# Hybrid decoder layer: memory rows first, value and gate columns in 384-wide units over eight banks, rank columns with the gate's second half

## The chip, the cores and the metric

The kernel runs on one core of one Trainium2 chip. The metric is the device time of one execution in microseconds; less is better.

## The reference, cut to what matters

One decoder layer on x (1024 tokens by 1024) and mem (256 rows by 1024), all float32:

```python
u = rms_norm(x, mix_norm)
proj = u @ w_in                                     # 1024 x 2832
q, k, v, g, r, mq = split_cols(proj, [512, 512, 768, 768, 16, 256])
gate_logit = r @ w_gate_up + b_gate                 # rank 16 -> 512
log_decay = log_sigmoid(gate_logit) / 16
o = chunk_gated_linear_attention(q * 128**-0.5, k, v, log_decay)   # 4 heads
mix = rms_norm(o, out_gain) * silu(g)
kv = rms_norm(mem, mem_norm) @ w_mem_kv             # 256 x 512
mem_o = softmax(mq k_mem^T / 8) v_mem               # 4 heads
h = x + concat([mix, mem_o]) @ w_out
h = h + moe(rms_norm(h))                            # 2 of 16 experts for each token
out = rms_norm(h, final_norm)
```

The change concerns only the two norms at the start and the products `u @ w_in` and `mem_n @ w_mem_kv`.

## The kernel before, in words

The program is written by hand, engine by engine, with semaphores. Each engine's instructions run in the order in which they stand, and SP's DMA issues too. There are four stages: norms and projections, the mixing stage (8 token tiles in a software pipeline, L1678 on PE), the expert stage, and the final sum and norm.

**Norms and turning.** `norm_tiles` (L455) walks ten tiles of 128 rows: eight of x, then two of mem. For each tile SP loads 512 KB into one of four buffers (`load_tile`, L525; the gains of both norms are loaded among the first four tiles), ACT squares and sums (`square_tile`, L800), POOL makes the reciprocal root (L656, L657), DVE multiplies by root and gain (`norm_tile`, L1060), and PE transposes the eight 128 x 128 blocks into two of banks 0 to 3 (`transpose_tile`, L1471; the instruction is at L1466). Every operand of the projections is held as two fp32r parts, a high one that ACT writes (`evac_high`, L806) and a low one, the rest, that DVE writes (`evac_low`, L1068). ACT and DVE do tile n - 1's parts after tile n's square and norm. PE then waits for all ten tiles (L1480) before it does any product.

**Units and pieces.** The columns of the weights are taken in units (`UNITS`, L249): memory keys, memory values, the 16 rank columns (loaded 128 wide), memory queries, two of keys, two of queries, three of values, three of gate; 14 units of 256 columns, but for the rank. A unit has two pieces of 4 of the 8 contraction blocks (512 KB). For each piece SP loads it (L544), ACT splits the high part (L828), DVE the low part (L1082), and PE does its products (L1529), three passes for each block: high by high, high by low, low by high. There are two piece buffers; the splits of the next piece stand ahead of the drains of this unit in ACT's and DVE's order.

**Two forms of product.** Keys, queries, rank and memory queries have the weight piece stationary and 512 tokens moving: 12 matmuls into each of banks 4 to 7 for a piece. Values and gate have a tile of x stationary and 256 weight columns moving: two token tiles share a bank, 24 matmuls of 256 columns for each bank and piece. A full bank is drained by ACT (even banks, and all of the gate's with Silu, L854) or DVE (odd banks, L1126) into `activations`.

**Gates.** With every piece of the key and query units PE does one `gate_logits` job (L1489, rank values `rT` moving), which ACT (L838 to L842) and DVE (L1092, L1097) turn into running sums, by way of banks 2 and 3.

**The end of the stage.** SP waits until the last bank is filled, then loads `ffn_gain` (L558) and the output weights (L560). POOL, DVE and PE wait for all drains (L709, L1131, L1539); then DVE clears the state (L1134) and the mixing stage begins.

Of the kernel before, what the change touches and what calls it, by code (L numbers as in the profile page):

```python
# [28 lines left out]
P = 128  # L29
# [26 lines left out]
def hybrid_layer(nc, x, mem, mix_norm, ffn_norm, mem_norm, final_norm, gla_w_in, gla_w_gate_up,  # L56
# [46 lines left out]
    with ExitStack() as ctx:  # L103
# [53 lines left out]
        HK, UNIT = KD // 2, 256  # L157
# [3 lines left out]
        pieces = later("weight_pieces", work_base, 0, [P, 2, 2, HK, UNIT])  # L161
        raw_pieces = work[:, 4096:4096 + 2 * HK * UNIT].rearrange("p (u k n) -> p u k n", u=2, k=HK)
# [9 lines left out]
        x_in = acts[:, 6144:10240].rearrange("p (u n) -> p u n", u=4)  # L172
        x_norm = acts[:, 10240:12288].rearrange("p (u n) -> p u n", u=2)
        junk = acts[:, 12288:16384].rearrange("p (u n) -> p u n", u=4)
# [18 lines left out]
        def cols(bank, n, parts):  # L193
# [8 lines left out]
        x_loaded, sumsq_ready, rstd_ready = sems("x_loaded", 4), sem("sumsq_ready"), sem("rstd_ready")  # L202
# [3 lines left out]
        piece_low, first_piece_used = sems("piece_low", 2), sem("first_piece_used")  # L206
        w_out_loaded = sem("w_out_loaded")
        job_filled, job_drained = sems("job_filled", 4), sems("job_drained", 4)
# [43 lines left out]
        FIRST_VG, ALL_UNITS = len(UNITS), len(UNITS) + 2 * MIX // UNIT  # L252
        FIRST_K = 4
        assert MEMW == N_MEM == UNIT and T == 1024 and HEADS == 4

        def kind_of(n):
            return UNITS[n][0] if isinstance(n, int) and n < FIRST_VG else "vg"

        def banks_of(n):
            return {"mem_k": (0, 1), "mem_v": (2, 3), "rank": (0, 1)}.get(kind_of(n), (0, 1, 2, 3))  # L260

        def fills(n, b):

            if isinstance(n, int):
                return sum(b in banks_of(m) for m in range(n))
            return n - (FIRST_VG - sum(b in banks_of(m) for m in range(FIRST_VG)))

        def next_piece(n, kh):

            return (n, 1) if kh == 0 else (n + 1, 0)  # L270

        def gate_at(n, kh):

            m = (n - FIRST_K) * 2 + kh if isinstance(n, int) else -1
            return m if 0 <= m < len(GATE_JOBS) else None
# [3 lines left out]
        def all_units(eng, unit):  # L279
            for n in range(ALL_UNITS):  # L280
                unit(n)

        def is_gate(n):
            return n >= FIRST_VG + MIX // UNIT

        def unit_result(n, b):

            bank, kind = psum[4 + b], kind_of(n)
            g, half = b // 2, slice(b % 2 * 512, b % 2 * 512 + 512)
            if kind == "mem_k":  # L290
                return mem_kT[:, b, :], bank[:, 0:N_MEM], M_SCALE
            if kind == "mem_v":
                return mem_v[:, b - 2, :], bank[:, 0:MEMW], 1.0
            if kind == "rank":
                return rT[:, half], bank[0:RANK, :], 1.0
            if kind == "mem_q":
                return mqT[:, g, half], bank[:, :], 1.0
            if kind in ("k", "q"):
                head = n % 2 * 2 + g
                at = (K_AT if kind == "k" else Q_AT) + head * P  # L300
                return blocks[:, b % 2 * 4:b % 2 * 4 + 4, at:at + P], cols(4 + b, 512, 4), 1.0 if kind == "k" else Q_SCALE
            at = (n - FIRST_VG) * UNIT
            return blocks[:, 2 * b:2 * b + 2, at:at + UNIT], cols(4 + b, 512, 2), 1.0
# [149 lines left out]
        assert TILES % 4 == 0 and MTILES == 2  # L453

        def norm_tiles(step):  # L455
            def all_tiles(eng):
                for u in range(4):
                    step(0, u)
                with eng.Fori(1, TILES // 4) as g:
                    for u in range(4):  # L460
                        step(g, u)
                for u in range(MTILES):
                    step(TILES // 4, u)
            return all_tiles

        def is_mem(g):
            return isinstance(g, int) and g == TILES // 4

        def tile_before(g, u):
            return (g, u - 1) if u > 0 else (g - 1, 3)  # L470

        def transposed_tile(g, u):

            if is_mem(g):
                return memT[:, :, :, u * P:(u + 1) * P]
            return xT[:, :, :, at_tile(g * 4 + u)]
# [47 lines left out]
        def _(sp):  # L524
            def load_tile(g, u):  # L525
                n = g * 4 + u
                hold(sp, norm_ready, n - 3)
                src = mem[0, u * P:(u + 1) * P, :] if is_mem(g) else x[0, at_tile(n), :]
                sp.dma_start(x_in[:, u, :], src).then_inc(x_loaded[u], 16)
                if is_zero(g) and u == 0:  # L530
                    sp.dma_start(mix_gain, mix_norm[0:1, :].partition_broadcast(P).rearrange("p a n -> p (a n)")).then_inc(mix_gain_loaded, 16)
                if is_zero(g) and u == 3:
                    sp.dma_start(mem_gain, mem_norm[0:1, :].partition_broadcast(P).rearrange("p a n -> p (a n)")).then_inc(mem_gain_loaded, 16)

            def load_unit_piece(n, kh):
                rows_k = slice(kh * HK, (kh + 1) * HK)
                hold(sp, piece_low[kh], n)
                if kind_of(n) != "vg":
                    _, src, at, width = UNITS[n]
                    cols_n = slice(at, at + width)  # L540
                else:
                    src, width, at = w_in, UNIT, (n - FIRST_VG) * UNIT + 2 * KEY
                    cols_n = slice(at, at + UNIT)
                sp.dma_start(raw_pieces[:, kh, :, 0:width], src[:, rows_k, cols_n]).then_inc(piece_loaded[kh], 16)  # L544


            norm_tiles(load_tile)(sp)

            def load_unit(n):
                for kh in range(2):  # L550
                    load_unit_piece(n, kh)

            all_units(sp, load_unit)


            for b in range(4):
                sp.wait_ge(job_filled[b], fills(ALL_UNITS, b))
# [77 lines left out]
        def _(pool):  # L635
# [24 lines left out]
            def tile_norm(g, u):  # L660
                pool.wait_ge(sumsq_ready, g * 4 + (u + 1))
                rms(rstd[:, u:u + 1], meansq[:, u:u + 1], sumsq[:, u:u + 1], 1).then_inc(rstd_ready, 1)

            for u in range(4):
                tile_norm(0, u)
            with pool.Fori(1, TILES // 4) as g:
                c.enter(g - 1, 4)
                c.mark()
                for u in range(4):
# [1154 lines left out]
```

## Time and profile before

| | |
|---|---|
| median of 3 runs | 944.29 us (938.02 to 946.72) |
| the profiled execution | 944.61 us, of which the span of the profile is 942.9 us |
| PE busy | 820.1 us (87%), 4502 matmuls |
| DVE, ACT, POOL busy | 455.1 (48%), 368.6 (39%), 208.3 us (22%) |
| share of the chain that ended last | PE 74%, DMA 11%, DVE 6% |
| mean granted TensorE clock | 0.93 of full speed |

The span runs from the first to the last instruction; 1.7 us of the execution lie around it. A matmul's duration runs until its result is written and overlaps the next one's, so the cost of one in a dense stretch is the distance from start to start: busy time of the group divided by the count.

### The profile page before, as it was taken

How to read it: one execution, taken by the hardware profiler on the slowest of the kernel's cores; microseconds unless marked ns; L12 is line 12 of the kernel's file. 1: busy time of each engine (PE TensorE's matmuls, PEld its weight loads, DVE VectorE, ACT ScalarE, POOL GpSimd, SP SyncE). 2: the span in 40 equal slices, each digit the busy share in tenths (PEclk: the TensorE clock that was granted, in tenths of full speed). 3: DMA queues.
4: the chain of work that ended last, by engine and by line, in shares of the span. 5: the costliest groups of instructions: out<-in, count | busy, mean ns of one | idle time of the engine just before them, and what ended most of it. 6: DMA issues, size and time to landing. Idle time of an engine off the chain costs nothing.

```text
span 942.9 us, 13868 instructions
## 1 busy us (share of the span) xinstructions
PE 820.1 (87%) x4502; PEld 674.7 (72%) x4503; DVE 455.1 (48%) x717; ACT 368.6 (39%) x593; POOL 208.3 (22%) x317
## 2 busy tenths in 40 slices
PE   4799999999999787999999999982999999999700
PEld 3687777899999787676775786541788888878600
DVE  5633233311111154545545545167497589665257
ACT  6522444411121253233242233140585488663211
POOL 2600000000000243323424432000231223121084
PEclk9999999999999956999999999895899999999955
DMA  7441111111110240030251241237699889966286
GB/s 245 118 112 45 44 45 41 33 54 53 46 45 1 89 180 0 1 112 23 90 198 75 86 158 55 103 131 252 217 384 345 310 305 402 403 240 261 111 304 252
DMA packets 64240, 140.76 MB, mean 149 GB/s; under 512 B 3713, under 2 KB 26273, under 8 KB 64193
## 3 DMA queue, kind: packets, MB, share of 16 engines
q1 hardware_dynamic: 54064, 104.87, 32.0%
q0 software_dynamic: 6528, 22.16, 7.0%
q10 hardware_dynamic: 3600, 13.11, 3.4%
q8 instruction: 30, 0.49, 0.2%
q14 instruction: 18, 0.14, 0.0%
HBM read 106.56 MB, written 33.55 MB: 149 GB/s over the span
## 4 chain that ended last, share of the span: by engine, by line
PE 74%; DMA 11%; DVE 6%; POOL 3%; issue 3%; ACT 2%; SPq 0%; DVEq 0%; POOLq 0%; ACTq 0%
PE bank L1529 29%; PE bank L1665 11%; PE bank L1758 10%; PE bank L1466 6%; DMA staging<-in_w_up 5%; PE bank L1556 5%; PE bank L1779 4%; DMA region_a<-in_x 2%; DMA activations<-y_rows,region_a 1%; PE bank L1624 1%; PE bank L1573 1%; POOL activations L781 1%; PE bank L1574 1%; PE bank L1645 1%; PE bank L1593 1%
## 5 line engine op out<-in xcount | busy, mean ns | idle before, releaser
L1758 PE MATMUL bank<-weight_parts,rowsT_parts 128*128 (+1 forms) x576 | 144.4, 400 | 2.4 <-DVE rowsT_parts L1397 1.4
L1529 PEld LDWEIGHTS bank<-weight_pieces,xT_parts 128*128 128x128 f32 x1152 | 138.4, 192 | 0.1
L1529 PE MATMUL bank<-weight_pieces,xT_parts 128*128 128x256 f32 x1152 | 138.4, 283 | 0.0
L1758 PEld LDWEIGHTS bank<-weight_parts,rowsT_parts 128*128 128x128 f32 x576 | 107.7, 191 | 25.8 <-issue 2.1
L1665 PE MATMUL bank<-weight_ring,region_a 128*128 128x512 f32 x256 | 121.8, 608 | 1.8 <-DVE region_a L1252 1.0
L1529 PE MATMUL bank<-xT_parts,weight_pieces 128*128 128x512 f32 x528 | 122.2, 391 | 0.0
L1529 PEld LDWEIGHTS bank<-xT_parts,weight_pieces 128*128 128x128 f32 x528 | 98.4, 188 | 26.2 <-issue 6.1
L726 POOL TENSOR_TENSOR work<-activations 128x256 f32<-128x256 f32 x56 | 39.6, 708 | 322.5 <-ACT activations L854 275.2
L1392 DVE TENSOR_TENSOR weight_parts<-staging,weight_parts x43 | 98.3, 2285 | 18.4 <-ACT weight_parts L975 17.3
L1082 DVE TENSOR_TENSOR weight_pieces<-work,weight_pieces 128x1024 fp32r<-128x1024 f32 (+1 forms) x28 | 33.2, 1187 | 117.9 <-ACT weight_pieces L828 117.9
L1556 PEld LDWEIGHTS bank<-work 128*128 128x128 f32 x384 | 56.5, 220 | 42.2 <-DVE work L1147 23.9
L975 ACT ACTIVATE weight_parts<-staging x43 | 82.6, 1920 | 5.9 <-issue 3.5
L1556 PE MATMUL bank<-work 128*128 128x64 f32 x384 | 57.7, 301 | 22.8 <-DVE work L1147 22.7
L1665 PEld LDWEIGHTS bank<-weight_ring,region_a 128*128 128x128 f32 x256 | 46.1, 193 | 43.0 <-issue 41.4
L828 ACT ACTIVATE weight_pieces<-work 128x1024 fp32r<-128x1024 f32 (+1 forms) x28 | 28.7, 1027 | 116.5 <-PE bank L1529 110.2
L1779 PE MATMUL bank<-weight_parts,hidT_parts 128*128 (+1 forms) x288 | 69.8, 391 | 2.0 <-DVE hidT_parts L1402 2.0
L1779 PEld LDWEIGHTS bank<-weight_parts,hidT_parts 128*128 128x128 f32 x288 | 53.8, 188 | 14.4 <-DVE hidT_parts L1402 2.3
L760 POOL COPY region_a<-region_a 128x1 int32 (+1 forms) x24 | 24.2, 1010 | 159.3 <-PE bank L1466 159.3
L876 ACT ACTIVATE work<-work 128x512 f32<-128x512 f32 x64 | 38.9, 628 | 43.7 <-POOL work L727 43.6
L1147 DVE TENSOR_TENSOR work<-activations,work 128x512 f32<-128x512 f32 x48 | 34.5, 718 | 31.5 <-ACT work L876 31.5
L656 POOL TENSOR_TENSOR stat<-stat,eps 128x1 f32<-128x1 f32 (+1 forms) x26 | 5.0, 193 | 182.8 <-ACT region_a L888 88.6
L727 POOL TENSOR_TENSOR work<-activations 128x256 f32<-128x256 f32 x56 | 42.3, 756 | 0.0
(225 smaller groups left out, 1078.2 us busy)
## 6 DMA issues: line engine op xcount, KB each, us to landing
staging<-in_w_up SPq DMA_DIRECT2D x28, 1024.0 KB, 9.4
staging<-in_w_down SPq DMA_DIRECT2D x15, 1024.0 KB, 10.1
work<-in_gla_w_in SPq DMA_DIRECT2D x22, 512.0 KB, 3.6
y_rows<-zeros SPq DMA_DIRECT2D x8, 1024.0 KB, 7.7
y_rows<-region_a ACTq DMA_DIRECT2D x12, 512.0 KB, 7.1
y_rows<-work ACTq DMA_DIRECT2D x12, 512.0 KB, 5.9
activations<-in_x SPq DMA_DIRECT2D x8, 512.0 KB, 4.8
weight_ring<-in_w_out SPq DMA_DIRECT2D x2, 2048.0 KB, 12.4
```

The source lines that it names most:

```text
L726: pool.tensor_tensor(fh[:, :, 0, :], mid, bh[:, :, 0, :], ALU.subtract)
L727: pool.tensor_tensor(fh[:, :, 1, :], bh[:, :, 1, :], mid, ALU.subtract).then_inc(arg_ready, 1)
L876: act.activation(fac[:, n % 3, :], fac[:, n % 3, :], ACT.Exp, scale=GATE_SCALE).then_inc(exp_ready, 1)
L975: act.activation(slot_of(p, 0, slice(0, PIECE), e), raw_of(p, e), ACT.Copy).then_inc(part_high[p], 1)
L1147: dve.tensor_tensor(level_op[:, g % 2, :].rearrange("p (r x s) -> p r x s", x=2, s=s), keys_and_queries(t, s), fac[:, n % 3, :].rearrange( ...
L1392: dve.tensor_tensor(slot_of(p, 1, share, e), raw_of(p, e), slot_of(p, 0, share, e).bitcast(f32), ALU.subtract).then_inc(part_low[p], 1)
L1466: ins = pe.transpose(dst, src, ident[:, :])
L1529: ins = pe.matmul(o, stationary(a, k), moving(c, k), start=(kh == 0 and e == 0 and k == 0 and a + c == 0), stop=(kh == 1 and e == len(part ...
L1556: ins = pe.matmul(to, op[:, h, :], later_half, start=True, stop=True)
L1665: ins = pe.matmul(psum[bank][:, :], catT[:, t % 2, k, :], w_out_half[n][:, k, :], start=(k == 0), stop=(k == KD - 1))
L1758: ins = pe.matmul(psum[2 + 4 * u][:, :], rowsT[u][:, a, p * KD // 2 + k, :], slot_of(p, b, slice(k * 2 * FF, (k + 1) * 2 * FF), e), start= ...
L1779: ins = pe.matmul(psum[4 + n][:, :], hidT[:, u, a, k, :], slot_of(2, b, slice(k * D + n * 512, k * D + n * 512 + 512), e), start=(k == 0 a ...
```

## The change

The ten tiles are taken memory first, and written out instead of looped, with six input buffers instead of four. Pieces 0 to 3 (both memory units) are loaded, split and multiplied between the norms (`FIRST_PIECES`), and piece 4, the first of the gate's second half, between and behind the last four. Values and gate become four units of 384 columns with four pieces of 2 blocks each; each token tile has a bank of its own, so a piece is 6 matmuls into each of eight banks. The gate's second half comes before the memory queries and carries the 16 rank columns (400 moving columns); the rank unit is gone. Its 16 columns a tile are copied out, transposed by PE while the memory queries run, and copied to `rT` by DVE. The gate's first half and the two halves of the values come last. One semaphore counts filled banks, one for each of ACT and DVE counts drains.

```diff
-        UNITS = [("mem_k", w_kv, 0, MEMW), ("mem_v", w_kv, MEMW, MEMW), ("rank", w_in, 2 * KEY + 2 * MIX, P),
-                 ("mem_q", w_in, 2 * KEY + 2 * MIX + RANK, MEMW), ("k", w_in, KEY, UNIT), ("k", w_in, KEY + UNIT, UNIT),
-                 ("q", w_in, 0, UNIT), ("q", w_in, UNIT, UNIT)]
+        UNITS = ["mem_k", "mem_v", "g2", "mem_q", "k0", "k1", "q0", "q1", "g1", "v1", "v2"]
+        SOURCE = {... "g2": (w_in, G_COL + HALF_MIX, HALF_MIX + RANK), ...
+                  "g1": (w_in, G_COL, HALF_MIX), "v1": (w_in, V_COL, HALF_MIX), "v2": (w_in, V_COL + HALF_MIX, HALF_MIX)}
+        PIECES = [(unit, k, 2 if unit in BY_TILE else 4) for unit in UNITS for k in range(0, KD, 2 if unit in BY_TILE else 4)]
+        def banks_of(unit):
+            if unit in BY_TILE:
+                return tuple((t + 4) % 8 for t in range(TILES))
+            return {"mem_k": (4, 5), "mem_v": (6, 7)}.get(unit, (4, 5, 6, 7))
+        def drainer(unit, b):
+            return "act" if unit in ("g1", "g2") or b % 2 == 0 else "dve"
...
+        FIRST_PIECES = {2: 0, 3: 1, 4: 2, 5: 3, 6: 4, 8: 5}
...
+            load_tile(0)
+            load_gain(mem_gain, mem_norm, mem_gain_loaded)
+            load_tile(1)
+            load_tile(2)
+            load_gain(mix_gain, mix_norm, mix_gain_loaded)
+            load_unit_piece(0)
+            load_tile(3)
+            load_unit_piece(1)
+            load_tile(4)
+            load_tile(5)
+            load_tile(6)
+            load_unit_piece(2)
+            load_tile(7)
+            load_unit_piece(3)
+            load_tile(8)
+            load_tile(9)
...
+            for n in range(XT):                      # ACT
+                square_tile(n)
+                if n > 0:
+                    evac_high(n - 1)
+                if n in FIRST_PIECES:
+                    split_high(FIRST_PIECES[n])
+                if n == 5:
+                    drain_unit("mem_k")
+                if n == 7:
+                    drain_unit("mem_v")
+            evac_high(XT - 1)
...
+            for n in range(XT):                      # DVE
+                norm_tile(n)
+                if n > 0:
+                    evac_low(n - 1)
+                if n in FIRST_PIECES:
+                    piece_split_low(FIRST_PIECES[n])
...
+            def ranks_taken():
+                for s in range(2):
+                    dve.wait_ge(ranks_turned, s + 1)
+                    ins = dve.tensor_copy(rT[:, s * 512:s * 512 + 512], psum[s][0:RANK, :])
...
-            norm_tiles(transpose_tile)(pe)
-            pe.wait_ge(xT_low, XT)
...
-                return [(cols(4 + b, 512, 2)[:, e, :], x(slice((2 * b + e) * P, (2 * b + e + 1) * P)), w(slice(0, UNIT))) for e in range(2)]
...
+                        elif unit in BY_TILE:
+                            o, stationary, moving = psum[b][:, 0:width], xT[:, a, k0 + k, at_tile((b + 4) % 8)], w(c, k, slice(0, width))
...
+            def ranks_turned_over():
+                pe.wait_ge(drained["act"], drained_at("g2", banks_of("g2")[-1]))
+                for t in range(TILES):
+                    ins = pe.transpose(psum[t // 4][0:RANK, t % 4 * P:(t % 4 + 1) * P], rank_rows[:, t, :], ident[:, :])
...
+            for n in range(XT):                      # PE
+                transpose_tile(n)
+                if n in (2, 3, 4, 5):
+                    if n == 2:
+                        pe.wait_ge(xT_low, MTILES)
+                    piece_products(n - 2)
+                if n >= 6:
+                    pe.wait_ge(piece_low[0], 3)
+                    pe.wait_ge(xT_low, n - 3)
+                    bank_products(4, banks_of("g2")[n - 6])
+            pe.wait_ge(xT_low, XT)
+            for b in banks_of("g2")[4:]:
+                bank_products(4, b)
+            for i in range(5, len(PIECES)):
+                if gate_at(i) is not None:
+                    if gate_at(i) == 0:
+                        pe.wait_ge(ranks_ready, 1)
+                    gate_logits(gate_at(i))
+                if PIECES[i][0] == "mem_q" and ends_unit(i):
+                    ranks_turned_over()
+                if PIECES[i][0] == "g1":
+                    for u in range(2):
+                        pe.wait_ge(gate_summed[u], len(GATE_JOBS) // 2)
+                piece_products(i)
```

## Rows read from the trace of the kernel before

**Rows 1.** The chain that ended last: shares of the span, by engine and by line

```profile
PE 74%; DMA 11%; DVE 6%; POOL 3%; issue 3%; ACT 2%; SPq 0%; DVEq 0%; POOLq 0%; ACTq 0%
```

**Rows 2.** The same chain in order of time: start us, us, what

```profile
39.75 47.10 PE bank L1529 x240
...
87.90 11.10 PE bank L1529 x48
...
172.97 149.35 PE bank L1529 x1200
322.40 4.57 DMA region_a<-in_ffn_norm
```

**Rows 3.** Groups of 0 to 360 us: engine, shapes, count | busy, mean ns | idle before

```profile
L1529 PE MATMUL bank<-weight_pieces,xT_parts 128*128 128x256 f32 x1152 | 138.4, 283 | 0.0
...
L1082 DVE TENSOR_TENSOR weight_pieces<-work,weight_pieces 128x1024 fp32r<-128x1024 f32 x26 | 31.8, 1225 | 116.3 <-ACT weight_pieces L828 116.3
L828 ACT ACTIVATE weight_pieces<-work 128x1024 fp32r<-128x1024 f32 x26 | 27.4, 1058 | 113.5 <-PE bank L1529 107.2 <-DMA work<-in_w_mem_kv 6.3
...
L800 ACT ACTIVATE activations<-activations 128x1024 f32<-128x1024 f32 x10 | 10.5, 1051 | 4.5 <-DMA activations<-in_x 4.5
L842 ACT ACT_TABLE_LOAD x8 | 10.3, 1283 | 0.1
L1068 DVE TENSOR_TENSOR xT_parts<-bank,xT_parts 128x512 fp32r<-128x512 f32 x16 | 10.2, 682 | 0.0
...
L806 ACT ACTIVATE xT_parts<-bank 128x512 fp32r<-128x512 f32 x16 | 9.6, 597 | 5.8 <-PE bank L1466 5.3
...
L800 ACT ACTIVATION_READ_ACCUMULATOR activations<-activations 128x1 f32 x10 | 1.9, 192 | 0.0
```

**Rows 4.** In order of time: start us, us, engine, instruction, shapes, count [idle before]

```profile
3.18 0.64 SPq L533 DMA_DIRECT2D activations<-in_mem_norm  x1
...
12.45 1.28 DVE L1060 SCALAR_TENSOR_TENSOR activations<-activations,stat 128x1024 f32<-128x1024 f32 x1
...
13.65 1.28 DVE L1068 TENSOR_TENSOR xT_parts<-bank,xT_parts 128x512 fp32r<-128x512 f32 x2
...
13.79 1.97 PE L1466 MATMUL bank<-ident,activations 128*128 128x128 f32 x8 [0.62 <-DVE activations L1060]
...
39.75 8.68 PE L1529 MATMUL bank<-memT_parts,weight_pieces 128*128 128x256 f32 x48 [2.98 <-DVE weight_pieces L1082]
...
48.26 5.92 PE L1529 MATMUL bank<-weight_pieces,memT_parts 128*128 128x256 f32 x48
...
54.02 21.27 PE L1529 MATMUL bank<-xT_parts,weight_pieces 128*128 128x512 f32 x93
```

**Rows 5.** Busy by stretch: PE, PEld, DVE, ACT, POOL us (count), granted clock, DMA share, GB/s

```profile
24.00:32.00 8.00, 5.41 (x24) 4.21 (x23) 6.96 (x10) 6.16 (x11) 1.68 (x5) 1.00 0.58 193
...
330.00:345.00 15.00, 12.48 (x55) 10.76 (x55) 8.91 (x18) 6.37 (x17) 8.32 (x13) 0.50 0.76 281
```

**Rows 6.** PE transposes of 0 to 40 us: ns min/median/max

```profile
L1466 PE MATMUL bank<-ident,activations x80: 421/421/476, 7.9 to 36.3; 128*128 128x128 f32 x80
```

**Rows 7.** PE transposes of 450 to 600 us: ns min/median/max

```profile
L1466 PE MATMUL bank<-ident,region_a x72: 272/273/277, 449.9 to 588.2; 128*128 128x128 f32 x72
```

**Rows 8.** PE in order of time, near 87 and 450 us

```profile
86.78 1.12 PE L1489 MATMUL bank<-activations 16*128 16x512 f32 x2
...
449.87 1.04 PE L1466 MATMUL bank<-ident,region_a 128*128 128x128 f32 x8
```

**Rows 9.** DMA issues of 0 to 60 us: count, KB each, median us to landing

```profile
work<-in_gla_w_in SPq DMA_DIRECT2D x2, 512.0 KB, 3.8
...
activations<-in_mem_norm SPq DMA_DIRECT2D x1, 512.0 KB, 8.4
```

**Rows 10.** In order of time at the end of the products

```profile
322.34 0.60 ACT L854 ACTIVATE activations<-bank 128x512 f32<-128x512 f32 x1 [2.28 <-PE bank L1529]
```

More of the change, by code:

```diff
@@ L160, in hybrid_layer @@
         memT = later("memT_parts", acts_base, 0, [P, 2, KD, N_MEM])
[L161 to L162 removed]
+        pieces = later("weight_pieces", work_base, 0, [P, 2, 2, SLOT])
+        raw_pieces = work[:, 4 * SLOT:6 * SLOT].rearrange("p (u n) -> p u n", u=2)
         TILE_WORDS = 2 * MIX + 3 * KEY
@@ L256, in kind_of @@
[L256 to L270, printed above, removed]
@@ new lines, in hybrid_layer, with filled_at, drained_at @@
+        JOBS = [(unit, b) for unit in UNITS for b in banks_of(unit)]
+        def drainer(unit, b):
+            return "act" if unit in ("g1", "g2") or b % 2 == 0 else "dve"
+        def filled_at(unit, b):
+            return JOBS.index((unit, b)) + 1
+        def drained_at(unit, b):
+            mine = [job for job in JOBS if drainer(*job) == drainer(unit, b)]
+            return mine.index((unit, b)) + 1
+        DRAINS = {who: sum(drainer(*job) == who for job in JOBS) for who in ("act", "dve")}
@@ new lines, in unit_before, with ends_unit, uses_until, gate_at @@
+        def unit_before(unit, b):
+            users = [u for u, bank in JOBS if bank == b]
+            n = users.index(unit)
+            return users[n - 1] if n else None
+        def ends_unit(i):
+            return i + 1 == len(PIECES) or PIECES[i + 1][0] != PIECES[i][0]
+        def uses_until(i):
+            return sum(not ends_unit(j) for j in range(i + 1))
+        def gate_at(i):
+            unit, k, _ = PIECES[i]
+            n = UNITS.index(unit) - FIRST_K
+            return 2 * n + k // 4 if 0 <= n < 4 else None
@@ L452, in hybrid_layer, with transposed_tile @@
         XT = TILES + MTILES
[L453 to L476, printed above, removed]
+        FIRST_PIECES = {2: 0, 3: 1, 4: 2, 5: 3, 6: 4, 8: 5}
+        assert MTILES == 2
+        def transposed_tile(n):
+            if n < MTILES:
+                return memT[:, :, :, n * P:(n + 1) * P]
+            return xT[:, :, :, at_tile(n - MTILES)]
         def is_zero(v):
@@ new lines, in split_high @@
+            def split_high(i):
+                act.wait_ge(piece_loaded[i % 2], i // 2 * 16 + 16)
+                if i >= 2:
+                    used = PIECES[i - 2][0]
+                    if ends_unit(i - 2):
+                        act.wait_ge(job_filled, filled_at(used, banks_of(used)[-1]))
+                    else:
+                        act.wait_ge(piece_used, uses_until(i - 2))
+                act.activation(piece_view(pieces[:, i % 2, 0, :], i), piece_view(raw_pieces[:, i % 2, :], i), ACT.Copy).then_inc(piece_high[i % 2], 1)
@@ new lines, in drain_unit @@
+            def drain_unit(unit):
+                for b in banks_of(unit):
+                    if drainer(unit, b) == "act":
+                        act.wait_ge(job_filled, filled_at(unit, b))
+                        dst, of, scale = unit_result(unit, b)
+                        if unit == "g2":
+                            act.activation(rank_rows[:, (b + 4) % 8, :], psum[b][:, HALF_MIX:HALF_MIX + RANK], ACT.Copy)
+                        act.activation(dst, of, ACT.Silu if unit in ("g1", "g2") else ACT.Copy, scale=scale).then_inc(drained["act"], 1)
@@ L1543, in _ @@
+            for who in ("act", "dve"):
+                pe.wait_ge(drained[who], DRAINS[who])
             pe.wait_ge(state_zero, 1)
```

333 lines of the change are left out of this document (137 added, 196 removed).

## The prediction, made before the changed kernel ran

> **What bounds the kernel now.** I read the chain that ended last first: PE holds 74% of the span [rows 1]. In order of time it is one unbroken run of projection matmuls from 39.75 us until 322.4 us, broken only by the eight gate jobs [rows 2], and PE is never idle in it: the two groups of splits wait for PE and not the other way round (107.2 and 116.3 us of idle time on ACT and DVE) [rows 3]. So behind 39.75 us only two things shorten this stage: fewer PE microseconds, or an earlier start. Ahead of 39.75 us PE does 80 transposes and waits. In 24 to 32 us it is busy 5.41 of 8 us, DVE 6.96, ACT 6.16 [rows 5]: the ten tiles go at the pace of DVE and of the round trip over four engines, and PE has room there.
>
> The clock in that stretch must be read from durations. The granted-clock column says 1.00 [rows 5], but a transpose takes 421 ns against 273 ns later [rows 6, 7], and the first 48 memory matmuls of 256 columns take 8.51 us from start to the next group's start, the next 48 only 5.76 us [rows 4]. At 1.2 GHz 256 columns last 213 ns, in the second group one takes 120 ns; 8.51 us is then 30 at the lower and 18 at the higher level. So PE runs at 1.2 GHz through the whole front part and for some 6 us of dense work behind it.
>
> **Part 1, the products of values, gate and rank.** Removed: 1152 matmuls of 256 columns, 138.4 us, so 120.1 ns from start to start [rows 3]; and the rank unit, 48 of 512 columns at 11.10/48 = 231.3 ns [rows 2], 11.1 us. Together 149.5 us. Added: 576 matmuls of 384 columns and 192 of 400. The trace has neither width. The line through both rows is 8.9 ns + 0.434 ns a column: 175.7 ns and 182.6 ns, so 101.2 + 35.1 = 136.3 us, **13.2 us less**. Bounds: in proportion to the 512 row 173.5 and 180.7 ns (134.6 us, 14.9 less), in proportion to the 256 row 180.2 and 187.7 ns (139.8 us, 9.7 less). I take the line, since both ends are rows of the same loop and the new widths lie between them. Memory, query and key units keep their matmuls.
>
> The traced cost is above what a page of the Trainium skill states: TensorE: Matmul & The Clock Gate (Part 1, "Wait — 56ns, not 53.3ns?") has start to start N/2.4 GHz plus about 2.5 ns, thus 109.2 and 215.8 ns where the rows have 120.1 and 231.3. By the page, the edit would save 136.2 - 126.1 = 10.1 us.
>
> **Part 2, the ranks.** Eight transposes of the copied rank columns are new on PE's path. Eight transposes at the higher clock take 1.04 us [rows 8]; a gate job, also a 16-row operand, 1.12 us for two records. I take **1.2 us more**, from 1.0 to 1.5. Their two copies on DVE (0.68 us each, as the halves of L1068 [rows 3]) stand ahead of the masks and of the drain of bank 5. That bank is wanted only after the first gate job and bank 4 of the next unit, some 9 us after the copies; at nothing. The 16-column copies on ACT: a bank of g2 comes every 6 x 0.183 = 1.1 us, and its Silu of 384 columns takes under the 0.60 us of 512 [rows 10] and the copy some 0.2; hidden, and behind it lie 11 us of memory queries. The one extra table load for Silu (1.28 us [rows 3]) goes there too.
>
> **Part 3, the front.** In units of PE's work: before, at 54.0 us the ten tiles and both memory units were done [rows 4]. After the change I follow the engines in their order. DMA: six transfers of 512 KB had landed at 11.6 us before (the sixth issued at 3.2 [rows 4], 8.4 to land [rows 9]), and piece 0 is now the sixth. Piece 1 is the eighth, near 15.5 us; nobody wants it before 17. Later loads have several steps. The third tile's norm starts at 12.45 us and both low halves end at 14.9 us as before [rows 4]; with the low split of piece 0, 1.23 us, PE may begin piece 0 at **16.2 us**. A memory piece is 24 matmuls: 5.1 us at the lower clock, 2.9 at the higher; a tile's transposes 1.97 or 1.04 us [rows 4, 8]. PE is then the busiest engine: piece 0 until 21.3 (low), tile until 23.3 (low), piece 1 until 27.3 (half of it at either), and from there high: 28.3, 31.2, 32.3, piece 3 until 35.2. DVE needs 1.28 + 2 x 0.68 + 1.23 = 3.9 us a step and ACT 1.05 + 0.19 + 2 x 0.60 + 1.06 = 3.5 [rows 3, 4], so both keep step with PE's 3.9 to 4.3. The last four tiles each carry one bank of piece 4, 1.1 us. There the round trip leads again: norm, transposes, two high, two low halves, and a split or two drains beside them, 2.99 us a tile before (the last tile's first transpose some 26.9 us behind the first's [rows 6]) and some 3.3 now; the last transposes end at 46.5, its low halves at 48, four banks more (24 x 0.183 = 4.4) end at 52.4 us. That is with the higher clock throughout. These last four steps have PE busy about as little as the old front, which was at the lower clock; with 1.97 us of transposes and 2.0 us for a bank they take 4.0 us each, and the tail starts low: 57 to 59 us. I take the middle, 55 us. By then 48 matmuls of g2 are done as well (8.8 us), so what compares with 54.0 is 46.2: **7.8 us less**. The bounds: 52.4 gives 10.4 less; everything at the lower clock (piece 3 until 42.6, four steps of 4.0, a tail of 8.0: 66.6) gives 3.8 us more.
>
> **Part 4, what is at nothing.** POOL's ten small loads and constants stand behind the tenth norm, which comes some 11 us later; the first to need them is the first gate job near 105 us. Pieces of 2 blocks need a load, 0.8 us of ACT and 0.9 of DVE in each 8.4 us of PE. The load took 3.8 us for 512 KB [rows 9], now 384 KB, and is issued one piece ahead: hidden. The drains of the last gate half, eight on ACT at 1.05 us distance and under 0.60 each, are hidden as well. Behind the last matmul the same follows as before: one drain [rows 10], the clearing of the state, `ffn_gain`'s 4.57 us [rows 2]; all of it waits for this end, and nothing after it was prefetched in the time that is taken away. So the rest moves up whole.
>
> **Sum.** -13.2 + 1.2 - 7.8 = -19.8 us, on 944.6 us of the profiled execution, which is 0.3 us above the median: **925 us**.
>
> **The rivals.**
> - *The front earns little.* PE stays at 1.2 GHz between the norms. For: it was there for all of the old front, and in 330 to 345 us it was busy 12.48 of 15 us at a granted 0.50 [rows 5], so a busy share of 83% did not bring it back. Against: on the lower clock PE would be the one without gaps, and 6 us without gaps brought the higher clock at 46 us [rows 4]. Part 3 between 0 and -3.8: -12 + 0 to 3.8, so 933 to 937 us. Chance 0.17.
> - *Given back in the mixing stage.* It starts at a low clock, and its first tiles could start worse than now (another phase of the clock, the output weights' load against the first tiles). For: 0.50 in 330 to 345 us. Against: what precedes it (a dense run, then one drain) is the same. Half of the gain gone leaves 935; all of it gone 944. I take 940 us, chance 0.07.
> - *Slower: every change of bank costs.* PE now leaves a bank after 6 matmuls, before after 24 in these units and 12 in the others. Four units by four pieces by eight banks are 128 visits. If a visit costs 0.15 us it eats the 19.8 us, from 0.23 us on the kernel is over 1% slower; at 0.40 us, where the clock falls as well and part of the stage runs at 1.2 GHz, it is 51 us less 20: 976 us. Against: the 12-matmul units show no gap at all and the line through both widths leaves 8.9 ns for everything fixed. A page of the Trainium skill speaks for it: TensorE: Matmul & The Clock Gate ("A second HAM failure mode: psum-queue depth-cycling") tells of a kernel that cycled through banks, idled between groups of matmuls and lost clock to it. The trace has no such gap so far: PE is at 1.00 and without idle time while it cycles over four banks. Chance 0.04.
> - *A width of 384 costs as much as 512.* 768 x 231.3 ns = 177.6 us instead of 136.3: 41.3 us more, 966 us. Chance 0.02.
>
> **How the numbers follow.** The forecast, 918 to 931 us, has 0.70. About 1% (9.4 us) is what a measurement of this kernel tells from no change; the three runs before lie 0.9% apart. Below 934.9: the forecast and most of the first rival, 0.82. Within 1%: the rest of it and the second, 0.12. Slower: 0.06. The best sum is -14.9 + 1.0 - 10.4 = -24.3, 920 us, and with 4 us of scatter 916. The upper end goes to 937, where the first rival ends; beyond are the second, third and fourth.
>
> **What would show it.** Groups of L1529's successor with 384 columns near 176 ns from start to start, 400 near 183, none idle. The first memory matmuls near 16 us, the first dense stretch of g2 near 50 to 55 us. Durations of transposes in 23 to 50 us: 273 ns says high clock, 421 low. The last product near 302.5 us instead of 322.4, and from there to the end of the span the same 620.5 us. The prediction is wrong if the front ends beyond 58 us, if there is idle time ahead of the first matmul of a bank, or if the last stretch is not 620 us within 3.

## The result, and the profile after

The changed kernel took 914.81 us (median of 4 runs, 910.28 to 917.36) against 941.15 us for the kernel before beside it (4 runs, 936.57 to 946.72): a ratio of 0.9716, 95% interval 0.9668 to 0.9763, thus 26.3 us less. The forecast was 19.8 us less, 925 us; the time lies 1.2 us below the range of 916 to 937. A further five rounds (e5_after_again) gave 911.74 us and 0.9698 (0.9653 to 0.9742).

The page of the changed kernel: busy time by engine, the granted clock in 40 slices of the span, and the chain by engine.

```profile
PE 795.3 (87%) x4078; PEld 650.2 (71%) x4079; DVE 454.2 (50%) x722; ACT 369.7 (41%) x610; POOL 212.3 (23%) x317
...
PEclk9999999999999579999999999966999999999855
...
PE 73%; DMA 10%; DVE 6%; ACT 3%; POOL 3%; issue 3%; DVEq 0%; SPq 0%; ACTq 0%; POOLq 0%
```

PE still sets the end, with 24.8 us less busy time. The products are now at L1519 and the transposes at L1473. The chain in order of time (start us, us, what) answers to [rows 2]:

```profile
16.34 4.76 PE bank L1519 x24
...
44.25 41.89 PE bank L1519 x216
...
184.06 110.99 PE bank L1519 x624
295.06 4.96 DMA region_a<-in_ffn_norm
```

The stage ends at 295.1 us, not at 322.4: 27.3 us earlier, more than the whole gain by the medians. Behind it the span has 910.6 - 295.1 = 615.5 us, where the trace of before has 942.9 - 322.4 = 620.5. The groups of its first 310 us (count | busy us, mean ns | idle before), which answer to [rows 3]:

```profile
L1519 PE MATMUL bank<-xT_parts,weight_pieces 128*128 128x512 f32 x480 | 111.6, 392 | 0.0
L1519 PE MATMUL bank<-weight_pieces,xT_parts 128*128 128x384 f32 x576 | 100.0, 334 | 0.0
...
L1519 PE MATMUL bank<-weight_pieces,xT_parts 128*128 128x400 f32 x192 | 36.4, 347 | 0.6 <-DVE xT_parts L1064 0.5
...
L805 ACT ACTIVATE xT_parts<-bank 128x512 fp32r<-128x512 f32 x16 | 8.7, 596 | 7.9 <-PE bank L1473 7.9
```

The 384-column matmuls stand 100.0/576 = 173.7 ns apart and none waits. PE in the front, in order of time (start us, us, instruction, shapes, count [idle before]), answers to [rows 4]:

```profile
13.91 1.97 PE L1473 MATMUL bank<-ident,activations 128*128 128x128 f32 x8 [0.61 <-DVE activations L1056]
16.34 4.76 PE L1519 MATMUL bank<-memT_parts,weight_pieces 128*128 128x256 f32 x24 [0.45 <-DVE weight_pieces L1069]
20.93 1.04 PE L1473 MATMUL bank<-ident,activations 128*128 128x128 f32 x8
21.73 3.12 PE L1519 MATMUL bank<-memT_parts,weight_pieces 128*128 128x256 f32 x24
...
29.23 3.13 PE L1519 MATMUL bank<-weight_pieces,memT_parts 128*128 128x256 f32 x24
32.21 1.04 PE L1473 MATMUL bank<-ident,activations 128*128 128x128 f32 x8
33.32 1.36 PE L1519 MATMUL bank<-weight_pieces,xT_parts 128*128 128x400 f32 x6
...
41.58 1.09 PE L1473 MATMUL bank<-ident,activations 128*128 128x128 f32 x8 [1.62 <-DVE activations L1056]
42.43 1.34 PE L1519 MATMUL bank<-weight_pieces,xT_parts 128*128 128x400 f32 x6
44.25 30.98 PE L1519 MATMUL bank<-weight_pieces,xT_parts 128*128 128x400 f32 x168 [0.47 <-DVE xT_parts L1064]
```

What to see: eight transposes take 1.97 us before piece 0 and 1.04 us behind it, and still 1.09 us in the last tiles, where PE has gaps again. The clock rose inside piece 0 and stayed up. The dense stretch begins at 44.25 us.

### The profile page after: what moved, and what is told of

It is laid out like the page before. It is cut to its first block, busy times and chain, and to the rows that moved or that the text cites. A ratio compares the mean times of both kernels' runs of the same rounds, so it can differ in the third digit from the quotient of the medians.

```text
span 910.6 us, 13028 instructions
## 1 busy us (share of the span) xinstructions
PE 795.3 (87%) x4078; PEld 650.2 (71%) x4079; DVE 454.2 (50%) x722; ACT 369.7 (41%) x610; POOL 212.3 (23%) x317
## 4 chain that ended last, share of the span: by engine, by line
PE 73%; DMA 10%; DVE 6%; ACT 3%; POOL 3%; issue 3%; DVEq 0%; SPq 0%; ACTq 0%; POOLq 0%
PE bank L1519 28%; PE bank L1686 12%; PE bank L1779 10%; DMA staging<-in_w_up 6%; PE bank L1473 6%; PE bank L1800 5%; PE bank L1577 5%; PE bank L1666 1%; DMA activations<-y_rows,region_a 1%; DMA region_a<-in_x 1%; POOL activations L781 1%; PE bank L1645 1%; DVE work L1154 1%; PE bank L1614 1%; PE bank L1594 1%
## 5 line engine op out<-in xcount | busy, mean ns | idle before, releaser
L1519 PE MATMUL bank<-weight_pieces,xT_parts 128*128 128x384 f32 (+1 forms) x768 | 136.4, 337 | 0.6 <-DVE xT_parts L1064 0.5
L1519 PEld LDWEIGHTS bank<-weight_pieces,xT_parts 128*128 128x128 f32 x768 | 134.6, 188 | 1.3 <-DVE xT_parts L1064 0.8
L1686 PE MATMUL bank<-weight_ring,region_a 128*128 128x512 f32 x256 | 124.6, 619 | 1.8 <-DVE region_a L1259 1.0
L1779 PEld LDWEIGHTS bank<-weight_parts,rowsT_parts 128*128 128x128 f32 x576 | 107.2, 190 | 26.2 <-issue 2.7
L1519 PE MATMUL bank<-xT_parts,weight_pieces 128*128 128x512 f32 x480 | 111.6, 392 | 0.0
L1519 PEld LDWEIGHTS bank<-xT_parts,weight_pieces 128*128 128x128 f32 x480 | 89.4, 188 | 24.3 <-issue 6.1
L1069 DVE TENSOR_TENSOR weight_pieces<-work,weight_pieces 128x1024 fp32r<-128x1024 f32 (+2 forms) x30 | 32.6, 1086 | 124.0 <-ACT weight_pieces L815 123.9
L815 ACT ACTIVATE weight_pieces<-work 128x1024 fp32r<-128x1024 f32 (+2 forms) x30 | 28.5, 949 | 120.5 <-PE bank L1519 120.5
L1800 PEld LDWEIGHTS bank<-weight_parts,hidT_parts 128*128 128x128 f32 x288 | 54.8, 191 | 14.8 <-DVE hidT_parts L1409 2.3
```

What stands on the lines that cost most here:

```text
L1519: ins = pe.matmul(o, stationary, moving, start=(k0 + k == 0 and a + c == 0), stop=(k0 + k == KD - 1 and a == 1))
L1686: ins = pe.matmul(psum[bank][:, :], catT[:, t % 2, k, :], w_out_half[n][:, k, :], start=(k == 0), stop=(k == KD - 1))
L1779: ins = pe.matmul(psum[2 + 4 * u][:, :], rowsT[u][:, a, p * KD // 2 + k, :], slot_of(p, b, slice(k * 2 * FF, (k + 1) * 2 * FF), e), start= ...
L1800: ins = pe.matmul(psum[4 + n][:, :], hidT[:, u, a, k, :], slot_of(2, b, slice(k * D + n * 512, k * D + n * 512 + 512), e), start=(k == 0 a ...
```

## The experiments

All are built on the changed kernel unless said otherwise. "Products' end" is the issue of the `ffn_gain` load, which waits for the last full bank; "the first projection" is the first matmul with `weight_ring`, in the mixing stage. A filler is `pe.matmul(psum[b][:, 0:P], ident, ident)`, which computes nothing that is used.

**e1_nofront: the front undone.** PE does no product before the tenth tile; the splits of pieces 0 and 1 stay between the norms.

```diff
-        FIRST_PIECES = {2: 0, 3: 1, 4: 2, 5: 3, 6: 4, 8: 5}
+        FIRST_PIECES = {2: 0, 3: 1}
...
             for n in range(XT):                      # PE
                 transpose_tile(n)
-                ... products of pieces 0 to 4 between the tiles
             pe.wait_ge(xT_low, XT)
-            for i in range(5, len(PIECES)):
+            for i in range(len(PIECES)):
```

> The changed kernel with its front undone: all ten tiles are normed and turned first, then come all pieces; units, widths, banks and order of units are as changed. Theory A (the front gave 14 us, because PE went to the higher clock inside it; width and ranks gave 13.5): the products end near 308.8 us on the trace instead of 295.1, the first 48 memory matmuls again take about 8.5 us, and the time is about 13.7 us above the changed kernel, near 928.5 us. Rival B (the front gave the forecast 7.8 us and the new widths or the order of the units gave the rest): the products end near 303 us and the time is near 922.5 us.

Measured: 923.22 us, ratio 0.9848 (0.9774 to 0.9923); products' end at 307.7 us.

```profile
24.35 1.90 PE L1465 MATMUL bank<-ident,activations 128*128 128x128 f32 x8 [0.42 <-DVE activations L1052]
27.86 1.09 PE L1465 MATMUL bank<-ident,activations 128*128 128x128 f32 x8 [1.61 <-DVE activations L1052]
30.25 1.97 PE L1465 MATMUL bank<-ident,activations 128*128 128x128 f32 x8 [1.30 <-DVE activations L1052]
...
36.15 1.97 PE L1465 MATMUL bank<-ident,activations 128*128 128x128 f32 x8 [1.25 <-DVE activations L1052]
39.53 7.58 PE L1511 MATMUL bank<-memT_parts,weight_pieces 128*128 128x256 f32 x48 [1.41 <-DVE xT_parts L1060]
46.95 5.92 PE L1511 MATMUL bank<-weight_pieces,memT_parts 128*128 128x256 f32 x48
52.71 7.46 PE L1511 MATMUL bank<-weight_pieces,xT_parts 128*128 128x400 f32 x40
```

The front alone is worth 307.7 - 295.1 = 12.6 us of trace. The other 322.4 - 307.7 = 14.7 us are widths and ranks, 13.4, and memory units that end 1.3 us earlier (52.71 against 54.02 us), 0.2 of it by an earlier start and the rest by an earlier rise of the clock. By the products' end theory A's 308.8 stands within 1.1 us and rival B's 303 is 4.7 off. The median, 923.2 us, is nearer to B's 922.5 than to A's 928.5; but it contains the time behind the products, which was 612.8 us in this trace and 615.5 in the changed kernel's, and that time scatters (e5 and e6).

**e2_nofront_fill: e1 with six fillers behind each tile's transposes.**

> The kernel of e1_nofront with six filler matmuls (identity by identity, 128 columns, into a bank that nobody uses yet) behind each tile's transposes, so that PE has fewer gaps between the norms. They do no useful work. Theory A (the clock in the front follows how densely PE works): transposes fall from 421 to 273 ns within the first few tiles, the first 48 memory matmuls take 5.8 instead of 8.5 us, and the products end 2.7 to 5 us earlier than in e1_nofront, although PE does more. Rival C (the clock rises by time, or by the kind of matmul, not by how full PE is): transposes stay at 421 ns, and six fillers of 0.21 us in each tile make the front up to 3 us longer than in e1_nofront.

Measured: 922.93 us, 0.9834 (0.9764 to 0.9903); products' end at 303.6 us, 4.2 us before e1's, with 60 fillers more to do.

```profile
8.01 1.94 PE L1465 MATMUL bank<-ident,activations 128*128 128x128 f32 x8 [8.01 <-DVE activations L1052]
9.74 2.47 PE L1532 MATMUL bank<-ident 128*128 128x128 f32 x12
12.05 1.04 PE L1465 MATMUL bank<-ident,activations 128*128 128x128 f32 x8
...
36.94 6.01 PE L1511 MATMUL bank<-memT_parts,weight_pieces 128*128 128x256 f32 x48 [0.23 <-DVE xT_parts L1060]
```

From the second tile on, eight transposes take 1.04 to 1.10 us, and the memory group 6.01 instead of 7.58 us: with PE kept fuller the clock rises in the front too. Theory A holds. Rival C's sign, transposes that stay at 421 ns, did not come. As the fillers are ordinary matmuls, e2 alone leaves open whether transposes count towards the clock at all. e1's trace shows that they do: PE had done nothing but transposes there, and those at 27.86 us are at the higher level, before the clock falls again. The medians of e1 and e2, 0.3 us apart, do not tell that the clock rose in e2; e2's four times lie in two groups (918.6, 920.6 and 925.3, 927.3), a scatter that e6 and e10 trace to the mixing stage. The ends of the products do tell it.

**e3_visits3: three matmuls for each visit of a bank instead of six.**

```diff
-                for b in banks_of(PIECES[i][0]):
-                    bank_products(i, b)
+                for ks in ((0,), (1,)) if PIECES[i][0] in BY_TILE else (None,):
+                    for b in banks_of(PIECES[i][0]):
+                        bank_products(i, b, ks)
```

> The changed kernel with twice as many changes of bank in the value and gate units from piece 5 on: PE goes round the eight banks for the first block of a piece and then again for the second, so it leaves a bank after 3 matmuls, not 6. Same products, same sums. Theory (a change of bank costs nothing): the 576 matmuls of 384 columns stay at 173.7 ns from start to start and the time is that of the changed kernel, 915 us within 3. The rival of the prediction (every visit costs): 120 further visits add their price, 0.1 us each would be 12 us, and the distance from start to start would show it.

Measured: 909.9 us, 0.9683 (0.9622 to 0.9744). The group in this kernel:

```profile
L1519 PE MATMUL bank<-weight_pieces,xT_parts 128*128 128x384 f32 x576 | 100.0, 334 | 0.0
```

Twice the changes of bank, the same 100.0 us. A change of bank costs nothing here. The time is 5 us below the 915 expected, within the changed kernel's own scatter (909.2 to 918.9 us in e5).

**e7_g2late and e9_g2late_fill: piece 4 behind the last tile, then fillers in its place.**

```diff
             for n in range(XT):
                 transpose_tile(n)
...
-                if n >= 6:
-                    bank_products(4, banks_of("g2")[n - 6])    # with its waits
+                if n >= 6:                                     # e9 alone
+                    for _ in range(5): filler into bank 4, already drained
             pe.wait_ge(xT_low, XT)
-            for b in banks_of("g2")[4:]:
+            for b in banks_of("g2"):
                 bank_products(4, b)
```

> The changed kernel, with the memory units between the norms as there, but all eight banks of piece 4 (gate, second half) behind the last tile instead of four of them between the last four tiles. Theory (in the last four steps DVE and the round trip set the pace and PE has room for 1.1 us a tile): the products end 3.5 to 4.4 us later, near 299 us, and the time is about 4 us above the changed kernel. Rival (the banks of piece 4 lengthen the last four steps by what they take): less than 1 us between them. By the clock: if PE has more gaps there and falls back to the lower level, the last transposes show 421 ns and up to 3 us more are lost.

> The kernel of e7_g2late with five fillers (identity by identity, about 1.1 us at the higher clock, no useful work) where the changed kernel has one bank of piece 4, behind each of the last four tiles' transposes. In e7_g2late the products ended 7.3 us later than in the changed kernel, although the four banks moved are only 4.4 us, and its last two tiles and the start of the dense stretch were at the lower clock. If the remaining 2.9 us are the clock that those banks had held up: the fillers hold it up as well, the last transposes show 273 ns, and the products end near 299 us. If they are something else that goes with the order: they end near 302 us again.

Measured: e7 922.91 us, 0.9795 (0.9744 to 0.9849), products' end at 301.9 us; e9 917.74 us, 0.9743 (0.9696 to 0.9789), 298.9 us. The changed kernel, run beside e7, ended its products at 294.6 us. The last tiles of e7:

```profile
34.55 1.09 PE L1473 MATMUL bank<-ident,activations 128*128 128x128 f32 x8 [1.80 <-DVE activations L1056]
37.27 1.97 PE L1473 MATMUL bank<-ident,activations 128*128 128x128 f32 x8 [1.63 <-DVE activations L1056]
41.09 1.97 PE L1473 MATMUL bank<-ident,activations 128*128 128x128 f32 x8 [1.85 <-DVE activations L1056]
44.52 15.80 PE L1519 MATMUL bank<-weight_pieces,xT_parts 128*128 128x400 f32 x73 [1.46 <-issue]
```

and of e9:

```profile
37.23 1.09 PE L1473 MATMUL bank<-ident,activations 128*128 128x128 f32 x8 [0.51 <-DVE activations L1056]
38.16 1.28 PE L1549 MATMUL bank<-ident 128*128 128x128 f32 x10
41.05 1.09 PE L1473 MATMUL bank<-ident,activations 128*128 128x128 f32 x8 [1.61 <-DVE activations L1056]
...
43.72 16.53 PE L1519 MATMUL bank<-weight_pieces,xT_parts 128*128 128x400 f32 x89 [0.46 <-DVE xT_parts L1064]
```

Both last rows end at 60 us, where the view was cut: e9 has started 89 matmuls by then and e7, 0.8 us later in beginning, only 73. In e7 PE has gaps of 1.6 to 1.9 us ahead of the transposes of three tiles in a row and nothing behind them. It is busy 5.58 of the 12 us from 32.2, the clock falls (granted 0.65 of full speed in this stretch), and the dense stretch starts at the lower level. In the changed kernel and in e9 it is busy 8.97 and 9.00 us and the granted clock stays at 1.00, although there too one gap is 1.6 us long. The 7.3 us are 4.4 for four banks (24 x 183 ns) and, by subtraction, 2.9 for the clock. Useless matmuls in the same place take 3.0 us away: 298.9, as the theory said. My first expectation for e7, 3.5 to 4.4 us at the products' end and about 4 us in time, was wrong by leaving the clock to a side remark; the time is 11 us above e5's, and what is more than 7.3 of it lies behind the products.

**e4_mixwarm and e8_bothwarm: fillers ahead of the mixing stage.** e4 has 44 between the last drain and the first scores, e8 22 there and six behind each of the first two tiles.

> The changed kernel with 44 filler matmuls (identity by identity) on PE between the last drain and the first work of the mixing stage, where PE sits idle for 6 us. They do no useful work. Behind the products the changed kernel was 4.9 us shorter than the one before, 5.3 us of it in the first 80 us, where PE went back to the higher clock at 320 us, 25 us behind the products' end, while before it took 37 us. Theory D (the lower clock there costs time, and it falls because PE is idle after the products): with the gap filled PE enters the mixing stage at the higher clock (transposes and score matmuls at 270 ns instead of 395 to 420), and its first 80 us are 5 to 12 us shorter: 903 to 910 us. Rival E (the clock falls anyway once the sparse matmuls of the first tile run, or DVE and POOL set the pace there): the time stays within 2 us of 915.

> The changed kernel with fillers (identity by identity, no useful work) in its two idle stretches: six behind the transposes of each of the first two tiles, and 22 between the last drain and the mixing stage (44 of them took 11 us in e4_mixwarm and held the first scores back by 4 us, while the first projection still began 50 us behind the products; 22 take 5 us, which PE has). If the lower clock costs time in both places: piece 0 takes 2.9 instead of 4.8 us and the products end 1.5 to 2 us earlier, and the first projection starts 46 us behind them instead of 50: about 5 us less than the changed kernel, near 906 to 910 us. If only the records say so and other engines set the pace: the same time as the changed kernel within 1 us.

Measured: e4 912.44 us, 0.9723 (0.9657 to 0.9789); e8 911.61 us, 0.9681 (0.9635 to 0.9726). In e4 the 44 took some 10 us, so the first scores began 10.6 us behind the products instead of 6.1; the first projection still began 50.0 us behind them. Its time is neither the 903 to 910 us of theory D nor within 2 us of rival E's 915, and 0.7 us above e5's 911.74. The first tile began 4.5 us late and had made it up by the first projection. I read this as the worth of the higher clock, paid for by the surplus fillers; no run separates the two. In e8 piece 0 took 3.11 us, but the products ended at 294.1, only 0.5 us before e5's and not the 1.5 to 2 expected: the last tiles are paced by DVE and take most of it back. Its times are 907.7, 907.8, 909.2 and 914.1, 915.1, 916.2: two groups, the traced one of the upper, with the first projection 54.8 us behind the products. The median, 911.61 us, is that of e5 (911.74), as the rival had it, but the two groups show that the clock does cost time. Filling that one gap does not keep it up.

**e5_after_again and e6_before_again: second traces.**

> The changed kernel once more, for its time beside the other runs and for a second trace. Theory F (where the clock level falls and rises in the first mixing tiles differs from execution to execution, and the trace of before caught a long one): the products again end near 295 us, the first output projection again starts some 50 us behind them, and the time is 910 to 917 us. Rival G (the time behind the products is a trait of the kernel): the same 50.4 us to a tenth or two, here, and 55.7 us in every trace of before.

> The kernel before once more, for a second trace. Its products end at 322.4 us within 1.5 by either theory. Theory F: the first output projection starts some 50 us behind that, not 55.7, and the span is near 937 us, as four of its seven timed runs were. Rival G: 55.7 us again, and a span near 943 us.

Measured: e5 911.74 us; e6, the kernel before once more, 1.0017 (0.9981 to 1.0053) of itself, its eight times in two groups, 937.1 to 937.4 and 943.3 to 945.6. Its trace, of the lower group, has the products' end at 322.5 us and the first projection 49.4 us behind it, where the first trace has 55.7. The projections in the first trace (ns min/median/max, first and last start) and in e6:

```profile
L1665 PE MATMUL bank<-weight_ring,region_a x256: 592/592/1221, 378.1 to 631.5; 128*128 128x512 f32 x128
L1665 PE MATMUL bank<-weight_ring,region_a x256: 592/592/1219, 371.9 to 623.8; 128*128 128x512 f32 x128
```

Stretches (PE, PEld, DVE, ACT, POOL busy; granted clock; DMA share; GB/s) of the kernel before, first trace:

```profile
340.00:350.00 10.00, 8.97 (x42) 8.78 (x42) 5.23 (x11) 7.40 (x18) 4.65 (x7) 0.50 0.08 30
350.00:360.00 10.00, 10.00 (x40) 10.00 (x41) 2.84 (x8) 4.24 (x6) 0.00 (x0) 0.50 0.01 2
```

and of e6:

```profile
340.00:350.00 10.00, 8.94 (x51) 8.75 (x51) 6.21 (x14) 7.39 (x17) 4.65 (x7) 0.61 0.08 33
350.00:360.00 10.00, 7.72 (x56) 7.13 (x54) 4.89 (x16) 6.79 (x16) 3.35 (x6) 1.00 0.01 2
```

The same program does 40 matmuls in ten microseconds or 56, as the clock is at 1.2 GHz through them or back at 2.4. e5's first projection comes 49.9 us behind its products. Theory F holds: some 6 us come and go with the clock of the first mixing tiles, in both kernels (e8's trace has 54.8). The trace on which the prediction rested was one of the upper group.

**e10_stepfill and e11_before_stepfill: fillers in the first mixing tile, in both kernels.**

```diff
+            for _ in range(22): filler into bank 7      # behind the last drain
...
                     if a is not None:
                         scores(a, slot)
+                    if step == 0:
+                        for _ in range(5): filler into bank 7
```

> The changed kernel with 22 fillers between the last drain and the mixing stage and five behind each of the first five score groups of its first tile (no useful work). In the traces so far the first projection starts 49 to 50 us behind the products where PE's granted clock comes back before the 350-column matmuls of the first tile (e6_before_again, e5_after_again), and 55 us where it does not (before, e8_bothwarm). If gaps of PE in the first tile are what lets the clock fall: PE stays at 2.4 GHz through the first 30 us, the distance is 46 to 49 us in every trace, and the slow half of the timed executions is gone: five of six within 3 us of 908. If it falls all the same: two groups of times 7 us apart remain, as in e8_bothwarm (908 and 915).

> The kernel before the change with exactly the fillers of e10_stepfill (22 ahead of the mixing stage, five behind each of the first five score groups of its first tile; no useful work). Theory (its two groups of times, 936 to 938 and 943 to 946 us, are the clock of the first mixing tiles and nothing else): the times fall together within 2 us, near 935 us, the first projection starts 48.2 us behind the products as in e10_stepfill, and e10_stepfill is 27 to 28 us below it, which is then the change's worth with that scatter taken out of both. If the two groups come from elsewhere: they stay, 7 us apart.

Measured: e10 908.0 us, all six times between 906.8 and 908.5, 0.9637 (0.9605 to 0.9669): the fastest version. e11 937.27 us, 0.9953 (0.9925 to 0.9981), eleven times between 935.3 and 939.2 and one of 944.9, where the kernel before beside it had 12 of 17 above 942. Stretches of e10:

```profile
301.00:311.00 10.00, 9.17 (x79) 8.43 (x78) 6.15 (x12) 2.57 (x5) 6.85 (x10) 1.00 1.06 390
311.00:321.00 10.00, 8.74 (x76) 8.55 (x77) 7.26 (x16) 8.67 (x19) 4.64 (x7) 1.00 0.18 71
321.00:331.00 10.00, 6.74 (x46) 6.04 (x47) 4.79 (x15) 5.88 (x15) 3.76 (x6) 1.00 0.00 0
```

The clock stays up for 30 us and the first projection comes 48.2 us behind the products, the shortest of all traces; in e11 it is 49.1. (The "350-column matmuls" of the expectation for e10 have 192 columns.) Two parts of the expectation for e11 missed: the times lie within 4 us and not 2, and one of the twelve is still in the upper group; the clock of the first mixing tiles explains most of the scatter, and that one remains unexplained. With the same fillers in both, the medians are 29.3 us apart and the spans 29.7 us, the products' ends 28.3 us (322.5 and 294.2). The two fill kernels ran on different chips, so I take the traces' 28 us as the change's worth, not the third digit.

## Why the prediction was wrong

*What bounds the kernel* held: PE's unbroken stretch behind the front, and room on PE inside it. Both were used. One reading was loose: of the two groups of splits only ACT's waited for PE (107.2 us); DVE's 116.3 us are put down to ACT's split [rows 3], and so to PE only through it.

*Part 1, widths.* Forecast 13.2 us less, measured 149.5 - 100.0 - 35.2 = 14.3. A 384-column matmul takes 173.7 ns, not 175.7: the lower bound (in proportion to 512 columns) and not the line. One of 400 takes 183.4 ns (168 between 44.25 and 75.06 us), 0.8 above the line. An estimate by the Trainium skill (TensorE: Matmul & The Clock Gate, "Wait — 56ns, not 53.3ns?": N/2.4 GHz plus about 2.5 ns) is 162.5 and 169.2 ns and a gain of 10.1 us. This trace does not agree with it: its rows are 11 and 14 ns above, as those of before are 11 and 16, and as the change has 432 matmuls fewer, the gain is 4 us larger than by the page.

*Part 2, ranks.* Forecast 1.2 us more; the eight transposes hold PE from 85.97 to 86.77 us, 0.8. Nothing waited for the copies.

*Part 3, the front,* is the step that failed: 7.8 us forecast, and measured, by the same count, 54.0 - (48.65 - 8.8) = 14.2 (four banks of 4.4 us from 44.25 us end at 48.65). Its start was right (16.2 against 16.34 us), and so was what paced it. What failed was the clock that PE was given.

Piece 0 was priced low throughout, the next transposes low, piece 1 half low, and later transposes at 1.04 us, where the next group starts 0.8 us behind them: piece 3 ended near 32.1, not 35.2 us, 3.1 us. For the last four tiles I took the middle between the two levels, arguing that PE would be about as little busy as in the old front. It was (8.97 of 12 us from 32.2, against 5.41 of 8 [rows 5]), but the trace is at the upper level throughout, 2.6 us. The rest, 0.7 us, are steps of 3.1 instead of 3.3 us. The end with "the higher clock throughout", 52.4 us, was called a bound and was none, because pieces 0 and 1 in it were not at the higher clock. e2, e7 and e9 show the cause and not only the size: fillers alone raise the clock in a front without products, and taking the banks away from the last tiles lets it fall. e1 gives the front 12.6 us and not 14.2, as in e1's trace the memory units end 1.3 us earlier than before the change.

*Part 4* held in what it put at nothing: behind the front PE waited for no split, load or drain, and ACT's drains take 0.49 us. But the last stretch, forecast at 620.5 us with a miss of over 3 us as a sign of being wrong, took 615.5. The forecast took the one trace's 620.5 us for a constant of the program, and it is none: it was 615.5 and 615.4 us in the two traces of the changed kernel, 620.5 and 612.8 in those of the kernel before. With the same fillers in both (e10 and e11) it was 611.5 and 612.9 us, so at most 1.4 us of it is left for the change; the rest is scatter.

*Sum.* -14.3 + 0.8 - 14.2 = -27.7, against 27.3 by the products' ends; 0.4 us are not accounted for.

*Rivals:* the front earned more, not less; nothing was given back in the mixing stage; neither a change of bank (e3) nor the width of 384 cost anything. The Trainium skill (TensorE: Matmul & The Clock Gate, "A second HAM failure mode: psum-queue depth-cycling") tells of a kernel that cycles through banks, idles between groups of matmuls and loses throughput as its clock goes down and up. That did not happen here: no idle time stands before any of the 576, with 6 or with 3 matmuls a visit, and the granted clock is 1.00 there in both traces.

*Range:* with the terms as measured, the sum against the traced execution is 944.6 - 27.7 = 916.9 us, just inside the range. The measured 914.8 lies 2 us lower, and I put that down to the base: that execution belongs to the upper of two groups, and so did the median that I took for the kernel's (944.3, later 939 to 943 us). For scatter I had allowed 4 us without having looked for its cause.

What stays open: why the clock in the first mixing tile comes back early in one execution and late in the next (22 fillers ahead of it did not decide it, 25 more inside it did in 17 of 18 executions), and why 400 columns take 9.7 ns more than 384 where the slope between 256 and 512 gives 6.9.

## What to carry to other kernels

Work that is put into the idle time of a matmul engine can change its own price: here it pulled the clock up, and then the small operations around it were cheaper too (eight transposes 1.04 us instead of 1.97). Price such an edit at both levels, ask for each stretch whether the engine has gaps after the edit, and not before it. And take two traces of the baseline where its times fall into two groups: the one that the sum is made against may hold 6 us that no edit explains.

## What the runs showed of the hardware

- 47 fillers ahead of and in the first mixing tile, some 11 us of PE's time, removed the upper group of times (914 to 919 us in e5 and e8) and left all six between 906.8 and 908.5: matmuls that compute nothing can pay for themselves where PE would otherwise have gaps.
- A filler of 128 float32 columns takes 0.23 us at 2.4 GHz (22 in 5.15 us) and 0.43 us at 1.2 GHz (the first six of e8, in 2.56 us from start to the next group's start), and leaves two records.
- The granted-clock column reads 1.00 in the first 40 us, where transposes take 421 ns [rows 6]; in the mixing stage at 0.50 they take the same. In e1, where the clock rose and fell early, the column reads 0.50 in 30 to 39 us, again beside transposes of 1.97 us for eight, and 1.00 in 8 to 24 us, where they take as long. In these traces the durations, and not the column, tell the level of the first stretch.
